# Every third V row of the last three tiles moved from TensorE to VectorE in a PEER decoder step

## The diff under test

In the tiles 2, 3 and 4 the V rows 2, 5, 8, ... go to VectorE, which adds them to `acc` six slots behind the dot product of their slot (ten in tile 4); the tiles 1 and 0 stay as they were. The end of these three tiles adds `acc` and the two banks, where before that held for tile 4 alone.

```diff
+VECTOR_ROWS_BEHIND = {2: 6, 3: 6, 4: 10}
@@ rows_on_vector
     ns = n_slots(ORDER[-1])
+    out |= {(t, k) for t in ORDER[2:] for k in range(2, ns - (LAST_BY_VECTOR if t == ORDER[-1] else 2), 3)}
     return out | {(ORDER[-1], k) for k in range(ns - LAST_BY_VECTOR + 1, ns, 2)}
@@ vector, do_peer
-                        if t != ORDER[-1]:
+                        if t < 2:
                             add_row(t, k - STEP_SLOTS)
+                        elif k >= VECTOR_ROWS_BEHIND[t]:
+                            add_row(t, k - VECTOR_ROWS_BEHIND[t])
@@ vector, do_last
-                for k in range(n_slots(t) - (LAST_BY_VECTOR if t == ORDER[-1] else STEP_SLOTS), n_slots(t)):
+                for k in range(n_slots(t) - (STEP_SLOTS if t < 2 else VECTOR_ROWS_BEHIND[t]), n_slots(t)):
                     add_row(t, k)
@@ vector, do_final
-                    if t == ORDER[-1]:
-                        dve.wait_ge(v_used_d, by_dve[-1])
+                    if t > 1:
+                        dve.wait_ge(v_used_d, by_dve[slot_base[t] + n_slots(t) - 1])
                         drain(("po", t, hf), V.tensor_tensor(x1[t][0:tn, half], acc[:, half], bank[6 + hf][0:tn, :], ALU.add))
                         continue
```

## The computation

```python
def expert_block(args):                      # 128 experts per token
    xi, ii, gi = args
    h = jnp.einsum('nhkd,nd->nhk', peer_u[ii], xi)
    a = jax.nn.gelu(h.astype(f32), approximate=False) * gi
    return jnp.einsum('nhk,nhkd->nd', a.astype(x.dtype), peer_v[ii])

x2 = layer_norm(ALPHA * x1 + peer(x1, p), p['ln2_g'], p['ln2_b'])
```

## The kernel as it stood

| | |
|---|---|
| median of three runs | 2070.22 us (2056.51, 2070.22, 2074.32) |
| profiled execution, its own time | 2060.28 us |
| its span | 2058.5 us |
| busy: TensorE, VectorE, ScalarE, GpSimd | 1568.0, 1300.5, 442.8, 1231.8 us |
| moved by DMA | 675.08 MB, mean 328 GB/s |
| indirect gathers, by their packets | 609.25 MB of it |

### Profiler output for the unedited kernel

One profiled execution on the slowest core, in us unless ns is written; L12 is line 12 of the kernel. 1 busy time (PEld: TensorE's weight loads), 2 busy tenths in 40 slices (PEclk: granted clock), 3 DMA queues, 4 the chain that ended last, 5 costly groups with the idle time before them and its releaser, 6 DMA issues.

```text
span 2058.5 us, 16786 instructions
## 1 busy us (share of the span) xinstructions
PE 1568.0 (76%) x4829; PEld 793.0 (39%) x4829; DVE 1300.5 (63%) x3093; ACT 442.8 (22%) x1035; POOL 1231.8 (60%) x1370
## 2 busy tenths in 40 slices
PE   7988878889997887953786748577676856777676
PEld 5787564445544432421332313233232322222232
DVE  7821459888897677575886758455667435344344
ACT  2342121544332212111121102111112111111111
POOL 1081047666676656677576766666666665666664
PEclk9998979899998998987888978889788888889798
DMA  6362389988999989899799999999999998999997
GB/s 224 121 160 80 113 318 331 366 312 302 366 406 401 369 314 374 290 336 395 287 356 370 374 364 376 351 393 369 347 375 365 375 375 334 378 354 377 367 356 297
DMA packets 186699, 675.08 MB, mean 328 GB/s; under 512 B 20976, under 2 KB 23456, under 8 KB 186192
## 3 DMA queue, kind: packets, MB, share of 16 engines
q0 software_dynamic: 167056, 609.25, 78.8%
q1 hardware_dynamic: 17632, 59.51, 8.3%
q10 hardware_dynamic: 1920, 5.24, 0.7%
HBM read 669.71 MB, written 3.69 MB: 327 GB/s over the span
## 4 chain that ended last, share of the span: by engine, by line
PE 35%; DVE 21%; issue 15%; POOL 15%; DMA 6%; another core or an unknown queue 6%; ACT 2%; DVEq 0%; POOLq 0%; SPq 0%; ACTq 0%
PE bank L1004 17%; POOL region L672 5%; DVE region L1465 4%; DVE wring L1465 4%; POOL region L663 4%; POOL wring L663 4%; PE bank L899 3%; DMA region<-in_pv,region 2%; DMA wring<-in_pu,region 2%; PE first_banks L899 2%; DMA region<-in_pu,region 2%; PE bank L807 1%; PE bank L713 1%; PE first_banks L807 1%
## 5 line engine op out<-in xcount | busy, mean ns | idle before, releaser
L1004 PE MATMUL bank<-region,small 128*128 128x512 f32 (+1 forms) x1380 | 692.5, 653 | 259.9 <-issue 131.7
L672 POOL DMA_INDIRECT region<-in_pv,region x392 | 395.7, 1009 | 256.8 <-issue 97.8
L1004 PEld LDWEIGHTS bank<-region,small 128*128 128x128 f32 (+1 forms) x1380 | 273.9, 205 | 657.8 <-issue 536.0
L663 POOL DMA_INDIRECT region<-in_pu,region x298 | 312.8, 1050 | 188.9 <-issue 84.1
L1465 DVE CUSTOM_DVE_ANT_0 wring<-wring,first_banks 128x1024 f32<-128x1024 f32 x228 | 271.8, 1218 | 121.1 <-DMA wring<-in_pu,region 84.7
L663 POOL DMA_INDIRECT wring<-in_pu,region x278 | 275.9, 993 | 110.6 <-issue 79.8
L1758 ACT ACTIVATE small<-small,region 128x128 f32<-128x128 f32 (+1 forms) x503 | 169.9, 389 | 671.8 <-remote 207.5
L1465 DVE CUSTOM_DVE_ANT_0 region<-region,first_banks 128x1024 f32<-128x1024 f32 x156 | 186.6, 1218 | 64.0 <-DMA region<-in_pu,region 56.2
L1465 DVE CUSTOM_DVE_ANT_0 region<-region 128x1024 f32<-128x1024 f32 x142 | 171.3, 1224 | 41.0 <-DMA region<-in_pu,region 37.3
L1004 PE MATMUL bank<-discretisation,small 128*128 128x512 f32 (+1 forms) x200 | 108.2, 667 | 71.3 <-ACT small L1758 38.3
L1004 PE MATMUL bank<-wring,small 128*128 128x512 f32 x252 | 124.1, 632 | 30.7 <-issue 27.9
(11 more groups left out here) (343 smaller groups left out, 1930.0 us busy)
## 6 DMA issues: line engine op xcount, KB each, us to landing
wring<-in_w SPq DMA_DIRECT2D x100, 512.0 KB, 4.9
region<-in_pv,region POOLq DMA_INDIRECT x392
region<-in_pu,region POOLq DMA_INDIRECT x298
wring<-in_pu,region POOLq DMA_INDIRECT x278
region<-in_w SPq DMA_DIRECT2D x4, 512.0 KB, 6.2
small<-in_small ACTq DMA_DIRECT2D x1, 1669.0 KB, 8.3
xT<-in_xT SPq DMA_DIRECT2D x1, 1536.0 KB, 12.5
region<-in_x SPq DMA_DIRECT2D x3, 512.0 KB
```

Source lines behind the costliest of these rows:

```text
L663: pool.indirect_dma_start(ring_u[u_at.place[q]], None, io["pu"], bass.IndirectOffsetOnAxis(ind[:, k:k + 1], 0)).then_inc(g_u[u_at.place[q] ...
L672: pool.indirect_dma_start(ring_v[v_at.place[q]], None, io["pv"], bass.IndirectOffsetOnAxis(ind[:, k:k + 1], 0)).then_inc(g_v[v_at.place[q] ...
L1004: last = mm(bank[6 + hf][0:tn, :], diag[:, d % DIAGS, 0:tn], ring_v[v_at.place[q]][:, 512 * hf:512 * hf + 512], start=k == 0, stop=t > 1 a ...
```

## Expected

The prediction took the gathers to bound the kernel in the last three tiles; gains of 6 us at tile starts, 2.5 at the end and 5 in mid-tile, about 14 us, gave 2056 us, with a range of 2036 to 2076 us.

## Timing with the edit

About level: a run takes 0.43% more time than it did.

The changed kernel takes 2072.91 us (median of 35 runs), the kernel before, on the same chips, 2062.19 us (median of 35): 1.0043 times as long, with a 95% interval from 1.0025 to 1.0061. The ratio is of executions in the fast state, without five of the changed kernel that ran over 1.5% above its fastest; with these, the two medians are 1.0052 apart. The forecast was 2056 us; the change made the kernel slower.

The account below looks back on a forecast made before the run.

Parts of the forecast that it names:

- The gathers bound the kernel, and the additions lie off the path: Last three tiles: DMA 97 to 98% busy in mid-tile; about 120 additions, about 156 us, mostly off the path.
- The forecast of 80 us of VectorE in its busiest window: VectorE's busiest window shown: busy time goes from 64 to about 80 us of 100, so it has room.
- The V-place waits shrink: GpSimd's V gathers: time can come back from waits of 20.6 us for TensorE and 58.5 us for an unnamed source.
- GpSimd would wait for U places instead: GpSimd's V gathers: most of the time waited there would otherwise go to waiting for U places; no separate size given.
- half a point of DMA share comes back in mid-tile, 5 us: Mid-tile: the DMA share may rise by half a point, 5 us of about 1,000.
- 2 us back at each change of tiles: Three tile starts: a third fewer rows to catch up on returns perhaps 2 us at each, 6 us in the sum.
- 2.5 us at the end: Kernel end: the last gathers stand behind 7.40 us of TensorE work; a third of it, 2.5 us, comes back.
- The way to the other side: VectorE's order: one addition exposed at every fourth of 120 rows costs 39 us, ending at about 2095 us; no separate chance.
- the sum, which had the sign wrong: Whole kernel: gains of 6 + 2.5 + 5, about 14 us, giving 2056 us.

Follow-up runs that it names:

- thin additions: The changed kernel with each addition of the last three tiles cut from 1,024 columns to 64, the other columns left out of the sum; 1.0107 of the kernel before.

## Afterwards

### Why the prediction was wrong

**The main cause.** What cost the time is that every third V row left TensorE in the two tiles in which VectorE also searches for the next tile's experts; the loss shows as waits for U places, and it does not need the additions' time. (A U place is a buffer that a U gather fills and that the dot product on VectorE frees; a V place is freed by TensorE's matmuls or VectorE's addition.) With the rows moved in those two tiles alone (2 and 3) the kernel took 1.0085 (1.0065 to 1.0105) of the time before; in tile 4 alone, 1.0000 (0.9975 to 1.0026). With all rows moved and each addition cut from 1.28 to 0.28 us, by leaving most columns out of the sum, it took 1.0107 (1.0075 to 1.0139). With as many full additions and no row moved it took 1.0014 (0.9987 to 1.0042) or 1.0032 (1.0007 to 1.0057), by where an operand lay; so for the change itself, at 1.0043 (1.0025 to 1.0061), a part played by the additions is not excluded.

**Where the time went.** GpSimd's waits changed their kind. Before, it waited for V places, often and briefly; afterwards for U places, which a long search on VectorE withholds, for longer at a time, so that the gathers in flight ran out. The stretch from 932 to 2040 us in the kernel before and in the changed one (us, busy time and count of TensorE, its weight loads, VectorE, ScalarE and GpSimd, granted TensorE clock, DMA share, GB/s):

```profile
932.00:2040.00 1108.00, 765.87 (x1599) 312.79 (x1598) 641.50 (x1538) 174.44 (x511) 732.39 (x767) 0.85 0.96 364
```

```profile
932.00:2040.00 1108.00, 613.22 (x1095) 233.82 (x1093) 789.43 (x1657) 132.67 (x383) 784.15 (x759) 0.79 0.95 360
```

Worked out from the records of the DMA packets in this stretch: the DMA engines (mean of 16) stood idle for 50 us before and 59 us after. In the waits for V places and the 3 us behind each, the idle time fell from 30 to 15 us; in the waits for U places and the 3 us behind each, it rose from 18 to 32 us. So what one ring gave back, the other took.

| kernel | time against before | the profiled execution, us | its waits for U places, us | its DMA share |
|---|---|---|---|---|
| full additions, no row moved, both inputs in SBUF | 1.0032 | 2052.51 | 35.9 | 0.96 |
| before, with a 0.13 us memset before each U gather | 1.0040 | 2057.77 | 44.4 | 0.96 |
| the change, two PSUM banks freed | 1.0034 | 2058.23 | 45.4 | 0.96 |
| before | 1 | 2060.28 | 43.1 | 0.96 |
| tile 4 alone | 1.0000 | 2063.85 | 31.9 | 0.95 |
| full additions, no row moved, one input in PSUM | 1.0014 | 2071.58 | 66.9 | 0.95 |
| the change | 1.0043 | 2074.64 | 70.2 | 0.95 |
| tiles 2 and 3 alone | 1.0085 | 2081.53 | 77.8 | 0.95 |
| the change, banks freed, sum in PSUM | 1.0073 | 2083.40 | 107.6 | 0.93 |
| the change, thin additions | 1.0107 | 2084.18 | 104.8 | 0.93 |
| the change, thin additions and the memset | 1.0118 | 2084.56 | 101.9 | 0.93 |

The ratio is of many executions, the other columns are of one, and the chips differ (the kernel before took 2051 to 2062 us on them). Within the profiled executions the reading is plain: those with over 65 us of waits for U places took 2071 us or more, those with under 46 us took 2064 us or less, with rows moved or not. So such waits go with a long execution of any of these kernels; that they cause it, and by how much the moved rows make them more frequent, is argued from one profile each. Stalls of over 4.5 us for a U place, counted in the records of the last three tiles, were 3 in the kernel before (26 us), 5 in the changed one (38 us) and 11 with thin additions (90 us). Such a stall is seen in the changed kernel's VectorE at a search after a dot product (timeline: start, us, what, and in brackets the idle time before it and what ended it):

```profile
1539.66 1.21 DVE L1467 CUSTOM_DVE_ANT_0 wring<-wring,first_banks 128x1024 f32<-128x1024 f32 x1
...
1547.13 0.09 DVE L1349 MATCH_VALUE_LOAD region<-region,bank 128x8 f32 x1 [4.65 <-remote]
...
1554.84 0.30 DVE L1363 MAX8 region<-region 128x8 f32<-128x128 f32 x1 [5.34 <-remote]
1556.93 0.30 DVE L1363 MAX8 region<-region 128x8 f32<-128x128 f32 x1 [1.80 <-remote]
...
1562.53 0.43 DVE L1373 MAX8 region<-region 128x8 f32<-128x256 f32 x1 [2.09 <-remote]
...
1565.05 1.22 DVE L1467 CUSTOM_DVE_ANT_0 wring<-wring,first_banks 128x1024 f32<-128x1024 f32 x1
```

For 24 us no dot product was formed. Each step of the search waits for the one before it on the same engine, and four of these waits took 1.8 to 5.3 us. GpSimd, ten U rows ahead, stood still from 1559.1 to 1566.6 us, and the DMA share sank to 0.69 from 1560 to 1565 us and to 0.34 in the 5 us after. In the kernel before the same search had such late steps too:

```profile
1540.40 0.43 DVE L1371 MAX8 region<-region 128x8 f32<-128x256 f32 x1 [0.74 <-DVE region L1368]
1543.19 0.09 DVE L1372 MATCH_VALUE_LOAD region<-region 128x8 f32 x1 [2.37 <-remote]
...
1548.10 0.09 DVE L1376 MATCH_VALUE_LOAD region<-region 128x8 f32 x1 [3.06 <-issue]
...
1550.90 1.22 DVE L1465 CUSTOM_DVE_ANT_0 wring<-wring,first_banks 128x1024 f32<-128x1024 f32 x1 [2.30 <-remote]
```

There GpSimd stood still for 2.3 us only, because the search kept the dot products away for 14 us instead of 24. It was not that GpSimd had more U places left: by the records it was five U gathers ahead of the last dot product when this search began, and three in the changed kernel. Over all stretches of more than 8 us without a dot product in tiles 2 and 3 it was 4.0 ahead at their start on average in the kernel before and 3.4 in the changed one, but 5.4 with thin additions and 5.4 with the sum in PSUM. So an issuer that is further ahead when a search begins fits these two kernels, and does not fit the change itself.

**The prediction, step by step.**

- *The gathers bound the kernel, and the additions lie off the path.* Right in the main. Some 120 additions on VectorE, with no row moved, cost 0.1 to 0.3%. The forecast of 80 us of VectorE in its busiest window came out at 88; the additions took 16.2 us of it, as forecast, and the window held 36 dot products instead of 30.
- *The V-place waits shrink.* Right: from 125 to 37 us. The step that failed is the next one, *that half a point of DMA share comes back in mid-tile, 5 us.* The prediction itself had said that GpSimd would wait for U places instead, for most of that time, and still counted a gain: it put the price of those waits under the gain. They took all of it: the waits for U places rose from 43.1 to 70.2 us, the 15 us of DMA time won behind V places were lost behind U places, and the DMA share went from 0.96 to 0.95, some ten microseconds of 1,108.
- *2 us back at each change of tiles.* Not seen: the stretch from 1650 to 1750 us went from a share of 0.92 to 0.89, that from 900 to 1000 us from 0.89 to 0.87; only that from 1300 to 1400 us gained, from 0.97 to 0.98.
- *2.5 us at the end.* About one: from the last U gather to the end 31.9 us, 32.9 before. The 7.40 us of TensorE work left the chain, and most of that time stayed.
- *The way to the other side: additions that wait in VectorE's order hold back the dot products, 39 us.* The side was right, the mechanism was not. The full additions waited some 10 us in all for their V rows, and cutting their time made the kernel slower, not faster.
- What the prediction had not seen at all, that an addition with both inputs in SBUF stretches a gather issue from 0.945 to 1.85 us, is real and gave no time back when it was taken away: with two banks freed and the sum in PSUM the issues were back at 0.95 us and the kernel took 1.0073 (1.0047 to 1.0099), no less than 1.0034 (1.0009 to 1.0058) with the sum in SBUF and all else equal.
- That 2072.91 us still lies in the stated range of 2036 to 2076 us is the width of the range, and no credit to the sum, which had the sign wrong.

**What stays open.** Why fewer rows on TensorE make the stalls longer. That GpSimd then issues without a break fits the kernels with thin additions and with the sum in PSUM, but the run that was to slow it did not: a memset of 0.13 us vanished in the 0.30 us between two gathers. A rival was not varied by itself: TensorE, with less to do, was granted less clock, 0.79 of full speed over the stretch where it had 0.85 (an average between its two levels), and its commonest matmul took 727 instead of 654 ns on average. The waits for V places, which TensorE frees, fell all the same. Nor was it tried to move the searches out of these tiles. And the change's own 0.43% is small: the kernel before with that memset, whose issue interval did not change, came out at 1.0040 (1.0015 to 1.0065). What can be told rests on the larger effects, 0.85 to 1.18%, and these kernels lost more than the change did.

### What to carry to other kernels

A wait is worth the time that the resource behind it idles in it and just after it, and not its sum: here the DMA engines stayed busy through a typical V-place wait (2.8 us) and dropped only in the 2 us behind it. Where two rings hold the same issuer, price the second before counting a gain from the first: take one wait away, and the issuer meets the other. Before moving work to an engine with free time, ask in which stretches it holds the places that the issuer needs next. Moved there, the work cost up to 1%; moved elsewhere (tile 4 alone) it cost nothing and gave nothing.

### What the runs showed of the hardware

- A gather of 128 rows of 4 KB takes GpSimd 0.945 us to issue and 0.30 us until the next. Beside a VectorE addition with two SBUF inputs the issue takes 1.85 us in the median; with the sum in PSUM, 0.948 us.
- In the kernel before, the DMA engines were fully busy through GpSimd's waits for V places, at a share of 0.74 in the first us after such a wait and of 0.59 in the second, and back at 0.92 in the third (means over 41 waits, worked out from the packet records).
- A step on VectorE that waits for the step before it on the same engine starts within 0.1 us in four cases of five, but up to 8 us late now and then, in every kernel here, before and after. Worked out over the searches of nine of the traces, each gather counted from the start of its issue: with up to three gathers in flight at most about 1 in 10 steps came over 0.5 us late, with four about 2 in 10, with five about half, of some 20 steps. That goes with the gathers; that they cause it was not tested.
- A small GpSimd instruction between two gathers can be free: 378 memsets of 0.13 us moved the interval from 1.25 to 1.26 us.
